# An encoder trunk on 8 cores: order of the split weights and products around the last feed-forward's start, and extra products in the convolution's norm

**Profile.** How to read it: one execution, slowest core, us unless ns; L and a number is a source line. 1 busy time by engine, 2 the same in 40 slices (tenths; PEclk the granted TensorE clock), 3 DMA queues, 4 the chain that set the end, 5 groups by cost and what they waited for, 6 DMA issues and landing times.

```text
span 477.2 us, 7594 instructions; the slowest of 8 cores (474.2 to 477.2 us)
## 1 busy us (share of the span) xinstructions
PE 455.1 (95%) x2955; PEld 381.2 (80%) x2955; DVE 342.7 (72%) x651; ACT 265.3 (56%) x396; POOL 13.6 (3%) x15
## 2 busy tenths in 40 slices
PE   3999999999989999999999999999989799999994
PEld 3989888888869967676787676999987577889883
DVE  0988356044563877988789744999976969997992
ACT  2942250133356767575576534544828599877972
POOL 1620000000000000000000000000000000000000
PEclk9999999999999999999999999999998899999998
DMA  7988994052200968885589999755662699999921
GB/s 201 330 222 276 316 327 145 0 168 99 88 1 2 297 231 258 275 253 188 176 257 301 342 343 312 258 187 189 196 223 84 186 295 312 331 311 319 336 117 46
DMA packets 19924, 104.94 MB, mean 220 GB/s; under 512 B 2352, under 2 KB 5296, under 8 KB 8752
## 3 DMA queue, kind: packets, MB, share of 16 engines
q1 hardware_dynamic: 19744, 104.28, 67.8%
q10 hardware_dynamic: 144, 0.17, 0.3%
HBM read 103.92 MB, written 0.52 MB: 219 GB/s over the span
## 4 chain that ended last, share of the span: by engine, by line
PE 88%; DVE 4%; ACT 2%; DMA 2%; POOL 2%; issue 1%; SPq 0%; ACTq 0%; DVEq 0%; POOLq 0%
PE ps L648 14%; PE ps L652 13%; PE ps L649 13%; PE ps L499 9%; PE ps L774 7%; PE ps L676 6%; PE ps L801 4%; PE ps L463 4%; PE ps L613 4%; DMA x_raw<-in_x_band 2%; POOL band_sumsq L421 2%; PE ps L594 2%; PE ps L514 2%; PE ps L528 1%; PE ps L661 1%; DVE w_lo L1304 1%
## 5 line engine op out<-in xcount | busy, mean ns | idle before, releaser
L1304 DVE TENSOR_TENSOR w_lo<-wring,w_hi 128x1024 fp32r<-128x1024 f32 (+1 forms) x148 | 168.0, 1162 | 27.3 <-ACT w_hi L962 24.9
L962 ACT ACTIVATE w_hi<-wring 128x1024 fp32r<-128x1024 f32 (+1 forms) x148 | 146.4, 1011 | 61.6 <-PE ps L652 53.9
L652 PE MATMUL ps<-w_hi,h_lo 128*128 128x512 f32 (+1 forms) x192 | 72.2, 376 | 2.5 <-DVE h_lo L1494 2.5
L648 PE MATMUL ps<-w_hi,h_hi 128*128 128x512 f32 (+1 forms) x192 | 74.1, 386 | 0.0
L649 PE MATMUL ps<-w_lo,h_hi 128*128 128x512 f32 (+1 forms) x192 | 72.0, 375 | 0.0
L652 PEld LDWEIGHTS ps<-w_hi,h_lo 128*128 128x128 f32 x192 | 36.5, 190 | 9.5 <-DVE h_lo L1494 3.0
L648 PEld LDWEIGHTS ps<-w_hi,h_hi 128*128 128x128 f32 x192 | 36.5, 190 | 8.8 <-issue 2.5
L649 PEld LDWEIGHTS ps<-w_lo,h_hi 128*128 128x128 f32 x192 | 36.6, 191 | 6.0
L1438 DVE SCALAR_TENSOR_TENSOR acc<-z,chan,acc 128x128 f32<-128x128 f32 x136 | 36.9, 341 | 0.0
L648 PE MATMUL ps<-w_hi,a_hi 128*128 128x512 f32 x88 | 35.2, 400 | 0.0
L649 PE MATMUL ps<-w_lo,a_hi 128*128 128x512 f32 x88 | 34.6, 393 | 0.0
(11 more groups left out here) (223 smaller groups left out, 730.4 us busy)
## 6 DMA issues: line engine op xcount, KB each, us to landing
wring<-in_w_up SPq DMA_DIRECT2D x40, 1024.0 KB, 7.7
wring<-in_w_dn SPq DMA_DIRECT2D x22, 1024.0 KB, 10.6
wring<-in_w_mix SPq DMA_DIRECT2D x13, 1024.0 KB, 16.3
wring<-in_w_conv SPq DMA_DIRECT2D x8, 1024.0 KB, 10.8
wring<-in_w_up_last SPq DMA_DIRECT2D x8, 512.0 KB, 5.8
wring<-in_w_proj SPq DMA_DIRECT2D x4, 1024.0 KB, 6.2
x_raw<-in_x_band SPq DMA_DIRECT2D x8, 352.0 KB, 9.6
bias<-in_near SPq DMA_DIRECT2D x1, 1024.0 KB, 20.3
```

The lines of the kernel that those rows point to most:

```text
L648: pe.matmul(into, x_hi, w_hi[:, buf, cols], start=start, stop=False)
L652: return pe.matmul(into, x_lo, w_hi[:, buf, cols], start=False, stop=stop)
L962: se.activation(w_hi[:, buf, 0:words], unit_in(j), ACT.Copy).then_inc(hi_ready, 1)
L1304: ve.tensor_tensor(w_lo[:, buf, 0:words], unit_in(j), w_hi[:, buf, 0:words].bitcast(F32), ALU.subtract).then_inc(lo_ready, 1)
```

**Old kernel.**

| what | us |
|---|---|
| median of 3 runs | 478.12 (477.67 to 507.83) |
| the profiled execution, its own time | 479.01 |
| its span on the slowest core (core 4) | 477.2 |
| PE busy in the span | 455.1 (95%) |
| DVE busy | 342.7 (72%) |
| ACT busy | 265.3 (56%) |
| PE's share of the chain that ended last | 88% |
| DMA, over the span | 104.94 MB, 220 GB/s |

**Task.**

```python
def _swiglu(h, wg, wu, wd):
    return (jax.nn.silu(h @ wg) * (h @ wu)) @ wd

def _conv_module(h, w1, b1, w_dw, b_dw, ln_g, ln_b, w2, b2):
    ...                                   # pointwise, GLU, depthwise conv of width 31
    z = jax.nn.silu(_layernorm(z, ln_g, ln_b))
    return z @ w2 + b2

def reference(...):
    for layer in range(DEPTH):            # DEPTH = 2
        h = _rmsnorm(x, g_mix[layer])
        ...                               # layer 0: x += mixers; layer 1: x += _conv_module(h, ...)
        h = _rmsnorm(x, g_ffn[layer])
        x = x + _swiglu(h, f_wg[layer], f_wu[layer], f_wd[layer])
    return _rmsnorm(x, g_final)
# D_MODEL = 1024, D_FF = 2816, SEQ = 1024
```

**Modification.** VectorE makes the remainders of the feed-forward's units 0, 1 and 2 ahead of x's addition (before: unit 0 alone), unit 3 ahead of the first four h_lo, unit 4 between the two groups of four, unit 5 behind them. TensorE runs the first two units in another order: for both units and both halves the two products with h_hi, and then the four with h_lo. Eight matmuls of 128 columns on the identity stand behind the transposes of x, and two more ahead of the transposes of y's second and third groups; they write bank 1, and nobody reads their result.

```diff
+WARM_NORM, WARM_TURN = 8, 2
...
-            def keep_warm(products):
+            def keep_warm(products, bank):
                 for n in range(products):
-                    pe.matmul(ps[:, 7, 0:P], ident[:, :], ident[:, :], start=True, stop=True)
-
-            keep_warm(WARM_UP)
+                    pe.matmul(ps[:, bank, 0:P], ident[:, :], ident[:, :], start=True, stop=True)
+
+            keep_warm(WARM_UP, 7)
...
+            def first_units(unit0, width):
+
+                parts = [(k, part) for k in range(2) for part in range(2)]
+                for k, part in parts:
+                    if part == 0:
+                        pe.wait_ge(*low_of(unit0 + k))
+                        pe.wait_ge(h_hi_ready, NT + k + 1)
+                    into, buf, cols = ps[:, bank_of(0) + part, 0:width], (unit0 + k) % UNIT_BUFS, slice(part * width, (part + 1) * width)
+                    pe.matmul(into, h_hi[:, k, :], w_hi[:, buf, cols], start=k == 0, stop=False)
+                    pe.matmul(into, h_hi[:, k, :], w_lo[:, buf, cols], start=False, stop=False)
+                for k, part in parts:
+                    pe.wait_ge(h_lo_ready, NT + k + 1)
+                    into, buf, cols = ps[:, bank_of(0) + part, 0:width], (unit0 + k) % UNIT_BUFS, slice(part * width, (part + 1) * width)
+                    last = pe.matmul(into, h_lo[:, k, :], w_hi[:, buf, cols], start=False, stop=False)
+                    if part:
+                        last.then_inc(unit_done, 1)
...
-                    for k in range(NT):
+                    if g == 0 and layer:
+                        first_units(unit0, width)
+                    for k in range(2 if g == 0 and layer else 0, NT):
                         j = unit0 + NT * g + k
...
             last.then_inc(x_turned, 1)
+            keep_warm(WARM_NORM, 1)
             for g in range(3):
                 pe.wait_ge(y_normed, g + 1)
+                if g:
+                    keep_warm(WARM_TURN, 1)
                 for n in third(g):
...
-            low(FFN_UNIT[1])
+            for j in range(3):
+                low(FFN_UNIT[1] + j)
             ve.wait_ge(x_tok_ready, 1)
...
             next_x(0, x2_ready, 0, half_done, 1)
             next_x(1, x2_ready, 1, unit_done, PROJ_UNIT + NT)
-            for j in range(1, UNIT_BUFS - 2):
-                low(FFN_UNIT[1] + j)
+            low(FFN_UNIT[1] + 3)
             turned_low(0)
+            low(FFN_UNIT[1] + 4)
             turned_low(1)
-            for j in range(UNIT_BUFS - 2, UNIT_BUFS):
-                low(FFN_UNIT[1] + j)
+            low(FFN_UNIT[1] + 5)
             ffn(1, UNITS_ALL)
```

**Predicted.** Where the change acts, TensorE was taken to set the pace. From 478.1 us, 4.1 us (wait 2.5, slow clock behind it 1.6) and 0.6 us (norm's dummies) come off: 473.4 us, between 471.4 and 476.6.

**Outcome.** Faster: a run takes 1.0% less time than it did.

| | before | after |
|---|---|---|
| time, us (median) | 478.24 | 473.16 (472.92 to 473.32) |
| ratio, 95% interval | | 0.9897 [0.9878, 0.9917] |
| span of the slowest core in the profile, us | 477.2 | 471.5 |
| spans of the eight cores, us | 474.2 to 477.2 | 470.7 to 471.5 |

The kernel is 5.1 us faster by the medians and 4.9 us by the ratio, 1.0%. In some executions, one of the four of the kernel before among them (507.83 us), the cores of one die run at a lower granted clock and the time is longer; the medians of the kernel before are over all executions, the ratios compare the others. The spread of the cores shrank from 3.0 to 0.8 us.

A forecast was written before the change was run, and what follows sets the result against it.

The forecast's parts named there:

- The whole 2.5 us of the wait back: Start of the last feed-forward: TensorE's 2.54 us idle before the first h_lo goes, the whole 2.5 us won.
- Two moved remainders cover most of the wait, eight h_hi products the rest: Ahead of x's addition: two remainders move into VectorE's idle 3.29 us, first h_lo 2.3 us earlier; eight products cover what's left.
- The slow stretch behind the wait lost 1.6 us: Behind the last feed-forward's wait: 4.00 us at a mean clock of 0.59 lost about 1.6 us, to be won back.
- The twelve dummy products in the convolution's norm: Norm's 1.36 us gap: slow clock behind it lost 1.7 us, dummies cost 0.8 us; 0.9 us left, weighed 0.6 us.
- Little given back through the loads: Last feed-forward: its weight loads move forward nearly as far; the last load had about 5 us to spare.
- The way named as the strongest to the slower side: Norm and feed-forward: clock falls anyway, dummies delay the projection 0.8 us, loads hand back 2.5 us: about 479 us.

**Why the prediction came out right, and where it didn't.**

The prediction said 473.4 us (471.4 to 476.6); measured were 473.16 us, and 473.59 us when the change ran again. The main cause of the gain is that TensorE's 2.54 us wait for the first h_lo is gone, and with it the stretch at about half clock that followed it on every core. It is gone because VectorE makes two of the three remainders in time that it had spent idle. With the order of remainders and products alone, without the dummies, the kernel took 472.46 us against 478.43 before, a larger gain than that of the full change (473.59 us on the same chip). So the total was right in part by luck: two terms were off, with opposite signs.

- The whole 2.5 us of the wait back: right. After, the first h_lo product follows the eight h_hi products without idle time, on every core.
- Two moved remainders cover most of the wait, eight h_hi products the rest: right. With the remainders moved and the products left in the old order the kernel was as fast (ratio 0.9936 beside 0.9935 with both, on a chip with a lower clock), and only 0.29 us of wait was left. The moved remainders carry the gain; for the products' order, which never ran by itself, the interval leaves room for about 1.5 us, the trace for 0.3 us.
- The slow stretch behind the wait lost 1.6 us: right in kind, for with the wait kept but filled with ten dummy products, the clock stayed up on all eight cores and the kernel was 2.1 us faster (0.9 to 3.2), but too small in size. The 1.6 us came from one core's rows. Over 7 us from just ahead of the end of the wait six cores stood at 0.76 and two at about 0.53, where the same wait costs about 2.9 us; the time is that of the slowest core, and the more cores there are, the more likely one drew the longer stretch. In the eight cores of the profile the part behind x's transposes shrank by 4.3 us on the median core, of which 1.7 us is clock, and the spread from 3.0 us before to 0.8 us after. Wait and clock together gave 5.7 us (4.9 to 6.5, the order alone) where the prediction had 4.1. In the profiled execution of that kernel no core's clock fell in the norm, and how much of the 5.7 us hangs on that isn't shown.
- The twelve dummy products in the convolution's norm, eight in TensorE's 1.36 us gap and four between the transposes behind it, of which the prediction said "If the clock holds, 0.9 us is left; weighed with the case that it doesn't, 0.6 us": this is the step that failed. The clock had fallen there on one core only, the one whose rows the prediction read. Taking the profiles of all kernels that keep the gap, it fell on 6 of 40 cores (1 of 16 with the chip's clock near 1, 5 of 24 on the chip with the lower one), and on none of the 24 with dummies. The dummies' price was paid by every core: 0.60 us from x_plus's transposes to the first projection product (4.44 us in place of 3.84). The prediction had 0.8 us for it. The kernel before with the dummies added and nothing else gained nothing (506.50 us against 506.26; by the ratio 0.6 us slower, interval -0.4 to 1.5 us), and the full change with the dummies taken out was 1.1 us faster. In place of 0.6 us won, the dummies lost 1.1 us, of which 0.6 us is seen in the rows.
- Little given back through the loads: right, the loads end some 20 us before the end in both traces.

The way named as the strongest to the slower side, the clock falling in both places anyway, didn't happen: it stayed at 1.00 on all eight cores in both.

The Trainium skill, TensorE: Matmul & The Clock Gate, section "What's actually happening", says of a kernel's start that the same kernel runs a different number of products at the low clock from run to run, because the gate's moment isn't tied to the kernel. The traces show a spread of the same kind in mid-kernel and between the cores of one run: the same 1.36 us gap left seven cores at 1.00 and one at 0.59, and the same 2.54 us wait cost between 1.4 and 2.9 us of clock.

The order alone gained 5.7 us on one chip and 3.3 us on the other, and the traces show a part of the reason. On the first the removed wait left all eight cores at a granted clock of 1.00. On the other it left all eight at 0.81 over the 7 us from 0.7 us ahead of the first h_lo product; one core that was followed for ten us had a mean of 0.81 without the wait and 0.83 with it. With the wait, that core's clock was at 1.00 for 5 us once it had risen again, so little clock was left to win.

What stays open: 0.5 of the 1.1 us (by the medians) by which the full change is behind the order alone; whether fewer dummies in the norm, short of the gap, would pay, which wasn't tried; and whether the clock accounts for all of the difference between the two chips, for the spans there differ by more than this between executions of one kernel.

**What to carry to other kernels.**

Where an engine waits for a result made by a queue of equal jobs, look in that queue for idle time ahead of it, and move there the jobs whose inputs are ready: that took 2.3 us off the path without any new work. Read a clock stretch on all cores before pricing it: a short gap that costs one core of eight is worth little, and filling it costs all of them, while a wait that drops the clock on every core, as the 2.54 us here, is worth its length plus what the clock costs, 1.4 to 2.9 us here, where the chip's clock is otherwise near 1. A filler must end before the awaited result is there: eight products of 0.22 us in a 1.36 us gap do not and put 0.27 us on the path, and of four more between the groups of transposes, some 0.9 us, 0.34 us came on top.

**What the runs showed of the hardware.**

- An equal gap doesn't give an equal clock. TensorE idle for 1.36 us before eight transposes: 6 of 40 cores fell to a granted clock of 0.59 to 0.66 over the next 4 to 5 us, costing some 1.4 to 1.8 us each. TensorE idle for 2.54 us (2.4 on the slower chip): 15 of 16 cores fell, for either of two lengths (mean 0.76 or 0.53 over 7 us, in one case 0.66). At the low level products of 512 columns come 0.43 us apart, at the high one 0.23.
- Products on the identity whose result nobody reads kept the clock up in a wait whose length didn't change (0.99 to 1.00 over 7 us on eight of eight cores, on the chip where the kernel without the wait stood at 0.81 in the same place).
- The same kernel took 478.4 us on one chip and 506.3 us on another. On the latter the mean granted clock of the cores was 0.90 to 0.94, and whole stretches stood at 0.81, between the two levels of 1.2 and 2.4 GHz (1.00 is 2.4). Windows of the kernel with the remainders alone, core 7:

```profile
380.00:386.00 6.00, 5.65 (x28) 4.42 (x27) 4.93 (x6) 3.22 (x5) 0.00 (x0) 0.98 0.73 251
388.80:395.80 7.00, 7.00 (x28) 5.80 (x28) 7.00 (x10) 5.71 (x6) 0.00 (x0) 0.81 0.66 248
```

The Trainium skill, TensorE: Matmul & The Clock Gate, section "Seeing it yourself", tells of a current limiter that puts a whole die at 13/16, 0.81, while three or more of its cores run dense matmuls. The 0.81 here agrees; that all eight cores ran through the same products with means of 0.98 to 1.00 in the runs that took 473 to 478 us does not.
